# Expert weights fetched as whole 2 MB matrices into a ring of six pairs, in place of 1 MB halves into a ring of thirteen

## The chip, the core and the metric

The kernel runs on one core of a Trainium2 chip. The time is device microseconds of one execution. A core has the engines PE (matmul), DVE, ACT and POOL, the engine SP, which issues most transfers, and 16 DMA engines, over which every transfer is spread.

## The reference, cut to what matters

Two model blocks follow one another on 1024 tokens of width 1024, in float32. The first has a mixer and then a mixture of 32 experts, of which each token uses two; the change lies in these experts:

```python
def expert_block(args):
    e, rows_tok, rows_w = args
    xb = tok[rows_tok]
    a = xb @ w_gate[e]                    # (1024, 512) per expert
    u = xb @ w_up[e]                      # (1024, 512)
    y = (jax.nn.silu(a) * u) @ w_down[e]  # (512, 1024)
    return (y * rows_w[:, None].astype(y.dtype)).astype(tok.dtype)
```

The second block (band attention, pooling, a gated feed-forward) is not touched. All weights of all experts are read: 32 experts with three matrices of 2 MB are 192 MB.

## The kernel before

A table of rows per expert holds at most 88 tokens (`CAP`); experts with more get extra blocks in a loop `over`, whose body runs as often as there are such blocks, and is issued behind the 32 experts. For each expert POOL gathers its rows (L1546, three row slots), PE transposes them (`turn_rows`, L1844, eight transposes), and then multiplies with the weights, 88 rows stationary and 512 weight columns moving. Float32 products are made of three passes with split operands (`product`, L143 to L145): an operand is split in a high part, copied by ACT (L1508), and a rest, subtracted by DVE (L1514).

A weight **unit** is half a matrix: 1 MB, 8 KB per partition (`UNIT` is 2048 floats). An expert has six: two of gate, two of up, two of down (index i from 0 to 5). `UNITS` gives their order: gate and up of an expert, then down of the expert before. A gate or up half is one run of 8 KB in each partition, as partition p holds rows 8p to 8p + 7. A down half is two runs of 4 KB, since `down` puts row f*128 + p on partition p. Accordingly the hidden activation is transposed in four dense blocks of 128 columns (`turn_hidden`, L1849).

Units land in a ring of 13 slots (`RAW_SLOTS`): nine of the kernel's own and four lent by the residual's room `m.res`. Slot s has its own semaphore `raw_in[s]`. `load(engine, n)` waits until unit n - 13 has been split by DVE (`rest_done`), then issues unit n (L1502). `high` waits for the landing and for one of four split slots, `rest` follows, and PE waits for `rest_done`. Thus the order is fixed by program order on each engine and by these counts.

Before the expert loop the units are issued in three places. Unit 0 goes out during the first mixer's end (L1152), units 1 to 4 ahead of the last two stores of the normed rows in `head_norm_route` (L1158), units 5 to 12 in `route` as soon as those stores have landed (L1625). Units 13 and 14 wait for the first gather of rows to land, still in `route`; the others are issued from the expert loop's SP block (L1920). That block then waits for the last use of the lent slots, and for the count of all units split.

In the loop's PE order an expert's gate and up products are followed by the transposes of the next expert's rows, the down products of the expert before, and the transposes of the hidden rows. POOL adds each finished block of rows to the residual in HBM with a scatter (L1951), and then gathers the rows of a later expert.

Of the kernel before, what the change touches and what calls it, by code (L numbers as in the profile page):

```python
# [23 lines left out]
P = 128  # L24
SEQ = 1024
D = 1024
TT = SEQ // P
# [21 lines left out]
D_EXPERT = 512  # L49
CAP = 88  # L50
# [4 lines left out]
NL = GROUPS + EXPERTS  # L55
UNIT = 2 * D
OWN_SLOTS = 9
RAW_SLOTS = OWN_SLOTS + TT * D // UNIT
SPLIT_SLOTS = 4


# [10 lines left out]
ORDER = tuple(b % GROUPS * PER_GROUP + b // GROUPS for b in range(EXPERTS))  # L72
UNITS = _units()
# [81 lines left out]
class SplitRing:  # L155
# [15 lines left out]
    def place(self, s, use):  # L171
        return (self.first_raw if isinstance(use, int) and use == 0 else self.raw)[s]
# [905 lines left out]
def head_norm_route(nc, m, A):  # L1078
# [6 lines left out]
    with ExitStack() as mem:  # L1085
# [57 lines left out]
        @block.sync  # L1143
        def _(sp):
            for t in range(TT):
                sp.dma_start(m.res[:, t, :], A["x"][0, t * P:(t + 1) * P, :]).then_inc(m.x_in, 16)
            router.load(sp, A)
            sp.dma_start(g_col[:], A["norm2_g"].rearrange("o (p k) -> p (o k)", p=P)).then_inc(g_col_in, 16)
            sp.wait_ge(w_rest_done, KT)
            sp.dma_start(g_row, A["norm2_g"].to_broadcast([P, D])).then_inc(g_in, 16)  # L1150
            experts = ExpertSources(A)
            sp.dma_start(m.early_raw[:, 0, :], experts.source(*UNITS[0])).then_inc(m.expert_raw_in[0], 16)  # L1152
            for t in range(TT):
                if t == TT - 2:
                    sp.wait_ge(x_rest_done, TT)
                    for i in range(1, 5):
                        place = m.early_raw[:, i, :]
                        sp.dma_start(place.rearrange("p (f n) -> p f n", n=D) if UNITS[i][1] >= 4 else place,  # L1158
                                     experts.source(*UNITS[i])) \
                            .then_inc(m.expert_raw_in[i], 16)  # L1160
                sp.wait_ge(scaled_done, t + 1)
                sp.dma_start(m.hn_dram[t * P:(t + 1) * P, :], scaled[:, t % 2, :]).then_inc(stored[t % 2], 16)
                sp.dma_start(m.mixed_dram[t * P:(t + 1) * P, :], m.res[:, t, :]).then_inc(res_stored, 16)
# [289 lines left out]
class ExpertSources:  # L1453


    def __init__(self, A):
        self.gate = A["w_gate"][0].rearrange("e (p k) n -> e p (k n)", p=P)
        self.up = A["w_up"][0].rearrange("e (p k) n -> e p (k n)", p=P)
        self.down = A["w_down"][0].rearrange("e (f p) n -> e p f n", p=P)

    def source(self, b, i):

        e = ORDER[b]

        if i >= 4:
            return self.down[e, :, 2 * (i - 4):2 * (i - 3), :]
        return (self.gate, self.up)[i // 2][e, :, (i % 2) * UNIT:(i % 2 + 1) * UNIT]


class ExpertWeights(ExpertSources):  # L1470
# [1 line left out]

    FIRST = (3, 4, 5, 6, 7)

    def __init__(self, nc, m, mem, A):
        super().__init__(A)
        self.nc = nc
        own = mem.enter_context(nc.sbuf_tensor("expert_raw", [P, OWN_SLOTS, UNIT], F32))  # L1480
        order = tuple(s for s in range(OWN_SLOTS) if s not in self.FIRST)
        lent = m.res[:].rearrange("p (s h) d -> p s (h d)", h=UNIT // D)
        self.raw = [m.early_raw[:, s, :] for s in range(len(self.FIRST))] + [own[:, s, :] for s in order] + [lent[:, s, :] for s in range(RAW_SLOTS - OWN_SLOTS)]
        self.raw_in = m.expert_raw_in
# [8 lines left out]
    def place(self, s, i):  # L1493

        place = self.raw[s]
        return place.rearrange("p (f n) -> p f n", n=D) if i >= 4 else place

    def load(self, engine, n):
        if n >= RAW_SLOTS:
            engine.wait_ge(self.rest_done, n - RAW_SLOTS + 1)  # L1500
        e, i = UNITS[n]
        engine.dma_start(self.place(n % RAW_SLOTS, i), self.source(e, i)).then_inc(self.raw_in[n % RAW_SLOTS], 16)  # L1502

    def high(self, act, n):
        act.wait_ge(self.raw_in[n % RAW_SLOTS], 16 * (n // RAW_SLOTS + 1))
        if n >= SPLIT_SLOTS:
            act.wait_ge(self.used, n - SPLIT_SLOTS + 1)
        self.nc.scalar.activation(self.high_part[:, n % SPLIT_SLOTS, :], self.raw[n % RAW_SLOTS], ACT.Copy) \  # L1508
            .then_inc(self.high_done, 1)
# [40 lines left out]
def route(nc, m, A, router, weights, rows):  # L1550
# [3 lines left out]
    with ExitStack() as mem:  # L1554
# [64 lines left out]
        @block.sync  # L1619
        def _(sp):  # L1620
            for s in range(2):
                sp.wait_ge(m.norm2_stored[s], 16 * TT // 2)
            sp.wait_ge(m.mixed_residual_stored, 16 * TT)
            for n in range(len(weights.FIRST), RAW_SLOTS):
                weights.load(sp, n)  # L1625
            sp.wait_ge(rows.landed[0], 16)
            for n in range(RAW_SLOTS, RAW_SLOTS + 2):
                weights.load(sp, n)

        @block.tensor  # L1630
        def _(pe):
# [164 lines left out]
def experts(nc, m, A, weights, taken):  # L1796
# [3 lines left out]
    with ExitStack() as mem:  # L1800
# [115 lines left out]

        @block.sync
        def _(sp):
            for n in range(RAW_SLOTS + 2, len(UNITS)):
                weights.load(sp, n)  # L1920

            for s in range(OWN_SLOTS, RAW_SLOTS):
                last_use = max(range(s, N_UNITS, RAW_SLOTS))
                sp.wait_ge(weights.rest_done, last_use + 1)

            def over(j):
                e = sp.value_load(m.over_table[0:1, bass.ds(j, 1)], min_val=0, max_val=EXPERTS - 1)
                sp.wait_ge(weights.rest_done, j * 6 + N_UNITS)
                for i in range(6):
                    if i >= 4:  # L1930
                        source = weights.down[bass.ds(e, 1), :, 2 * (i - 4):2 * (i - 3), :].rearrange("o p f n -> p (o f) n")
                    else:
                        source = (weights.gate, weights.up)[i // 2][bass.ds(e, 1), :, (i % 2) * UNIT:(i % 2 + 1) * UNIT] \
                            .rearrange("o p n -> p (o n)")
                    sp.dma_start(weights.place(i, i), source).then_inc(weights.raw_in[i], 16)

            count = over_count(sp)
            over_blocks(sp, count, over)
# [121 lines left out]
        def _(act):  # L2060
# [46 lines left out]
            def over(j):  # L2107
                act.wait_ge(x_turned, j + (EXPERTS + 1))
                x_high_part(act)
                for i in range(6):  # L2110
                    act.wait_ge(weights.raw_in[i], (j + (len(range(i, N_UNITS, RAW_SLOTS)) + 1)) * 16)
# [2114 lines left out]
class Shared:  # L4226


    def __init__(self, nc, ctx):
# [21 lines left out]
        self.expert_raw_in = [self.sem(f"expert_raw_in{s}") for s in range(RAW_SLOTS)]  # L4251
# [104 lines left out]
```

## Time and profile before

| what | value |
|---|---|
| time, median of 3 runs | 2443.94 us (2440.33 to 2446.4) |
| span of the profiled execution | 2441.9 us |
| PE busy | 2320.5 us (95%) |
| DVE busy | 1759.6 us (72%) |
| ACT busy | 1142.5 us (47%) |
| POOL busy | 394.2 us (16%) |
| HBM read / written | 373.48 / 59.76 MB |

One execution is profiled; its instructions and transfers have times from the start of the span. Busy shares are means over stages with different limits, so each stage is read by itself. A DMA share of 1 means that all 16 engines are moving packets all the time; it can pass 1 as packets of one engine overlap. A transfer's time to landing counts from its issue to its last semaphore increment. Matmuls are pipelined, so a busy PE is not PE at its peak.

### The profile page before, as it was taken

How to read it: one execution, taken by the hardware profiler on the slowest of the kernel's cores; microseconds unless marked ns; L12 is line 12 of the kernel's file. 1: busy time of each engine (PE TensorE's matmuls, PEld its weight loads, DVE VectorE, ACT ScalarE, POOL GpSimd, SP SyncE). 2: the span in 40 equal slices, each digit the busy share in tenths (PEclk: the TensorE clock that was granted, in tenths of full speed). 3: DMA queues.
4: the chain of work that ended last, by engine and by line, in shares of the span. 5: the costliest groups of instructions: out<-in, count | busy, mean ns of one | idle time of the engine just before them, and what ended most of it. 6: DMA issues, size and time to landing. Idle time of an engine off the chain costs nothing. (4 is left out here: it accounts for less than half of the span.)

```text
span 2441.9 us, 28694 instructions
## 1 busy us (share of the span) xinstructions
PE 2320.5 (95%) x10892; PEld 1764.2 (72%) x10892; DVE 1759.6 (72%) x1965; ACT 1142.5 (47%) x1413; POOL 394.2 (16%) x276
## 2 busy tenths in 40 slices
PE   7999999959999999996999999999979999998998
PEld 6777476846666666664878886677868888887887
DVE  5542497368999998886874444745589999887877
ACT  4221123226777777776534435822244344333434
POOL 3020100011232222221030001200123323310000
PEclk8999999969999999998999999999989999999999
DMA  5112024269999999996333324052212222216684
GB/s 169 44 35 72 26 75 158 112 260 317 372 377 371 367 363 364 368 361 228 137 100 125 121 69 165 2 172 104 78 52 85 90 85 87 87 52 243 227 294 158
DMA packets 212561, 425.74 MB, mean 174 GB/s; under 512 B 19446, under 2 KB 124918, under 8 KB 196040
## 3 DMA queue, kind: packets, MB, share of 16 engines
q1 hardware_dynamic: 203208, 407.09, 46.9%
q0 software_dynamic: 9216, 16.81, 3.0%
q8 instruction: 88, 1.44, 0.3%
q14 instruction: 49, 0.40, 0.0%
HBM read 373.48 MB, written 59.76 MB: 177 GB/s over the span
## 5 line engine op out<-in xcount | busy, mean ns | idle before, releaser
L143 PE MATMUL up_ps<-blocks_high,up_operand_high 128*128 128x512 f32 x616 | 240.7, 391 | 3.9 <-PEq L3264 3.9
L145 PE MATMUL up_ps<-blocks_high,up_operand_rest 128*128 128x512 f32 x616 | 240.4, 390 | 0.0
L1514 DVE TENSOR_TENSOR expert_rest<-expert_early_raw,expert_high 128x2048 fp32r<-128x2048 f32 x75 | 170.8, 2290 | 22.8 <-ACT expert_high L1508 22.2
L1951 POOL DMA_INDIRECT mixed_residual<-y_rows,row_ids x32 | 104.7, 3273 | 428.2 <-DVE y_rows L1894 428.2
L1508 ACT ACTIVATE expert_high<-expert_early_raw 128x2048 fp32r<-128x2048 f32 x75 | 143.4, 1914 | 27.0 <-DMA expert_early_raw<-in_w_up_dram 11.4
L1514 DVE TENSOR_TENSOR expert_rest<-expert_raw,expert_high 128x2048 fp32r<-128x2048 f32 x60 | 136.5, 2290 | 23.0 <-ACT expert_high L1508 22.7
L3733 DVE TENSOR_TENSOR up_operand_rest<-res,up_operand_high 128x512 fp32r<-128x512 f32 x152 | 141.3, 941 | 3.4 <-ACT up_operand_high L3689 3.4
L1514 DVE TENSOR_TENSOR expert_rest<-res,expert_high 128x2048 fp32r<-128x2048 f32 x57 | 129.7, 2290 | 18.2 <-ACT expert_high L1508 17.9
L2758 DVE TENSOR_TENSOR second_op_rest<-res,second_op_high 128x512 fp32r<-128x512 f32 x98 | 74.3, 761 | 93.4 <-ACT second_op_high L2595 93.4
L144 PE MATMUL up_ps<-plain_blocks_rest,up_operand_high 128*128 128x512 f32 x352 | 137.7, 391 | 0.0
L143 PEld LDWEIGHTS up_ps<-blocks_high,up_operand_high 128*128 128x128 f32 x616 | 116.1, 189 | 28.4 <-DVE up_operand_rest L3388 4.2
L145 PEld LDWEIGHTS up_ps<-blocks_high,up_operand_rest 128*128 128x128 f32 x616 | 116.1, 188 | 24.2
L143 PE MATMUL down_ps<-down_high 128*128 128x512 f32 x308 | 121.2, 393 | 6.8 <-DVE down_rest L4115 6.7
L1508 ACT ACTIVATE expert_high<-expert_raw 128x2048 fp32r<-128x2048 f32 x60 | 114.8, 1915 | 24.5 <-DMA expert_raw<-in_w_up_dram 12.9
L144 PE MATMUL down_ps<-down_rest,down_high 128*128 128x512 f32 x308 | 120.7, 392 | 0.0
L145 PE MATMUL down_ps<-down_high,down_rest 128*128 128x512 f32 x308 | 120.5, 391 | 0.0
L1508 ACT ACTIVATE expert_high<-res 128x2048 fp32r<-128x2048 f32 x57 | 109.5, 1921 | 18.7 <-DMA res<-in_w_up_dram 7.9
L3689 ACT ACTIVATE up_operand_high<-res 128x512 fp32r<-128x512 f32 x152 | 87.2, 621 | 64.7 <-PE up_ps L145 50.2
L143 PE MATMUL expert_up_ps<-expert_high,x_high 128*88 128x512 f32 x256 | 101.5, 397 | 5.3 <-DVE expert_rest L1514 5.3
L143 PE MATMUL expert_gate_ps<-expert_high,x_high 128*88 128x512 f32 x256 | 104.2, 407 | 2.3 <-DVE x_rest L1880 2.3
L143 PE MATMUL y_ps<-expert_high,hid_high 128*88 128x512 f32 x256 | 103.0, 403 | 2.0 <-DVE y_rows L1894 2.0
L144 PE MATMUL up_ps<-mixed_blocks_rest,up_operand_high 128*128 128x512 f32 x264 | 102.7, 389 | 0.0
(495 smaller groups left out, 6101.6 us busy)
## 6 DMA issues: line engine op xcount, KB each, us to landing
expert_early_raw<-in_w_gate_dram SPq DMA_DIRECT2D x27, 1024.0 KB, 25.9
expert_early_raw<-in_w_up_dram SPq DMA_DIRECT2D x24, 1024.0 KB, 23.2
expert_early_raw<-in_w_down_dram SPq DMA_DIRECT2D x24, 1024.0 KB, 25.4
expert_raw<-in_w_down_dram SPq DMA_DIRECT2D x22, 1024.0 KB, 24.5
res<-in_w_up_dram SPq DMA_DIRECT2D x88, 256.0 KB, 4.0
expert_raw<-in_w_up_dram SPq DMA_DIRECT2D x21, 1024.0 KB, 24.6
res<-in_w_gate_dram SPq DMA_DIRECT2D x20, 1024.0 KB, 25.7
res<-gated_products SPq DMA_DIRECT2D x77, 256.0 KB, 3.1
```

What stands on the lines that cost most here:

```text
L143: nc.tensor.matmul(out, w_high, x_high, start=start, stop=False, skip_group_check=goes_on)
L144: nc.tensor.matmul(out, w_high, x_rest, start=False, stop=False, skip_group_check=goes_on)
L145: return nc.tensor.matmul(out, w_rest, x_high, start=False, stop=stop, skip_group_check=goes_on)
L1508: self.nc.scalar.activation(self.high_part[:, n % SPLIT_SLOTS, :], self.raw[n % RAW_SLOTS], ACT.Copy) \
L1514: self.nc.vector.tensor_tensor(self.rest_part[:, s, :], self.raw[n % RAW_SLOTS], self.high_part[:, s, :].bitcast(F32), ALU.subtract).then_ ...
L1951: pool.indirect_dma_start(m.mixed_dram, bass.IndirectOffsetOnAxis(ap=ids, axis=0), y[:, s, :], None, bounds_check=SEQ - 1, oob_is_err=Fals ...
L2758: nc.vector.tensor_tensor(op_rest[:, n % SLOTS], operand(f, name), op_high[:, n % SLOTS].bitcast(F32), ALU.subtract) \
L3689: nc.scalar.activation(op_high[:, n % SLOTS], operand(n), ACT.Copy).then_inc(high_done, 1)
L3733: nc.vector.tensor_tensor(op_rest[:, n % SLOTS], operand(n), op_high[:, n % SLOTS].bitcast(F32), ALU.subtract) \
```

## The change

A matrix is now fetched by one transfer of 2 MB, 16 KB in a row per partition. For that, partition p holds rows 4p to 4p + 3 of a down matrix, and the hidden activation is transposed by taking every fourth column. The units stay what they are for the splits and products. The ring has six pairs of slots (12 MB) with one semaphore each; a pair is loaded once both its units have been split six pairs earlier. Only the very first matrix still comes as two halves, the first of them with a semaphore of its own. Ahead of the last two stores of normed rows now 5 MB are issued, in `route` 6 MB, and every other pair from the expert loop behind its wait for the first gather. The wait for the lent slots at the loop's end is dropped.

```diff
-RAW_SLOTS = OWN_SLOTS + TT * D // UNIT
+RAW_SLOTS = 12
+RAW_PAIRS = RAW_SLOTS // 2
...
-            sp.dma_start(m.early_raw[:, 0, :], experts.source(*UNITS[0])).then_inc(m.expert_raw_in[0], 16)
+            sp.dma_start(m.early_raw[:, 0, :], experts.source(0)[:, 0:UNIT]).then_inc(m.expert_first_in, 16)
...
-                    for i in range(1, 5):
-                        place = m.early_raw[:, i, :]
-                        sp.dma_start(place.rearrange("p (f n) -> p f n", n=D) if UNITS[i][1] >= 4 else place,
-                                     experts.source(*UNITS[i])) \
-                            .then_inc(m.expert_raw_in[i], 16)
+                    sp.dma_start(m.early_raw[:, 1, :], experts.source(0)[:, UNIT:2 * UNIT]).then_inc(m.expert_raw_in[0], 16)
+                    for q in range(1, len(ExpertWeights.FIRST) // 2):
+                        place = m.early_raw[:, 2 * q:2 * q + 2, :].rearrange("p s d -> p (s d)")
+                        sp.dma_start(place, experts.source(q)).then_inc(m.expert_raw_in[q], 16)
...
-        self.down = A["w_down"][0].rearrange("e (f p) n -> e p f n", p=P)
+        self.down = A["w_down"][0].rearrange("e (p j) n -> e p (j n)", p=P)
+        self.matrices = (self.gate, self.up, self.down)
...
+    def source(self, q):
+
+        b, i = UNITS[2 * q]
+        return self.matrices[i // 2][ORDER[b]]
...
-    FIRST = (3, 4, 5, 6, 7)
+    FIRST = (3, 4, 5, 6, 7, 8)
...
-    def load(self, engine, n):
-        if n >= RAW_SLOTS:
-            engine.wait_ge(self.rest_done, n - RAW_SLOTS + 1)
-        e, i = UNITS[n]
-        engine.dma_start(self.place(n % RAW_SLOTS, i), self.source(e, i)).then_inc(self.raw_in[n % RAW_SLOTS], 16)
+    def load(self, engine, q):
+        if q >= RAW_PAIRS:
+            engine.wait_ge(self.rest_done, 2 * (q - RAW_PAIRS) + 2)
+        engine.dma_start(self.pair[q % RAW_PAIRS], self.source(q)).then_inc(self.raw_in[q % RAW_PAIRS], 16)
 
     def high(self, act, n):
-        act.wait_ge(self.raw_in[n % RAW_SLOTS], 16 * (n // RAW_SLOTS + 1))
+        if n == 0:
+            act.wait_ge(self.first_in, 16)
+        else:
+            act.wait_ge(self.raw_in[n // 2 % RAW_PAIRS], 16 * (n // RAW_SLOTS + 1))
...
-            for n in range(len(weights.FIRST), RAW_SLOTS):
-                weights.load(sp, n)
-            sp.wait_ge(rows.landed[0], 16)
-            for n in range(RAW_SLOTS, RAW_SLOTS + 2):
-                weights.load(sp, n)
+            for q in range(len(weights.FIRST) // 2, RAW_PAIRS):
+                weights.load(sp, q)
...
-                last = nc.tensor.transpose(ps_hid[:, f, 0:CAP], hid[:, f * P:(f + 1) * P], m.ident[0:CAP, 0:CAP])
+                last = nc.tensor.transpose(ps_hid[:, f, 0:CAP], hid[:, f:D_EXPERT:FE], m.ident[0:CAP, 0:CAP])
...
-            for n in range(RAW_SLOTS + 2, len(UNITS)):
-                weights.load(sp, n)
-
-            for s in range(OWN_SLOTS, RAW_SLOTS):
-                last_use = max(range(s, N_UNITS, RAW_SLOTS))
-                sp.wait_ge(weights.rest_done, last_use + 1)
+            sp.wait_ge(rows_in[0], 16)
+            for q in range(RAW_PAIRS, N_UNITS // 2):
+                weights.load(sp, q)
```

## Rows read from the trace of the kernel before

**Rows 1.** The page, part 2: busy tenths in 40 slices of 61 us.

```profile
PE   7999999959999999996999999999979999998998
DMA  5112024269999999996333324052212222216684
```

**Rows 2.** Busy time by stage; (x) counts instructions, last DMA share and GB/s.

```profile
core 0: us, PE busy (x) PEld busy (x) DVE busy (x) ACT busy (x) POOL busy (x), PEclk, DMA share, GB/s
600.00:900.00 300.00, 300.00 (x1432) 204.40 (x1431) 273.83 (x172) 231.34 (x171) 81.00 (x34) 1.00 1.02 372
980.00:1120.00 140.00, 133.97 (x627) 88.71 (x625) 121.62 (x75) 100.54 (x75) 37.49 (x14) 1.00 0.92 330
```

**Rows 3.** L1502's waiters, whole and from 920; ACT's, SP's waits (us, times).

```profile
  ACT expert_high L1508: 48.0, 46
...
DMA to landing us min/median/max: 24.3/28.0/33.2
...
  DMA expert_raw<-in_w_up_dram: 12.9, 7
...
SPq L1502 <- DVE expert_rest L1514: 378.2, 150, 7.9
```

**Rows 4.** Timeline of PE, transposes L1844: start us, us, what.

```profile
700.69 0.77 PE L1844 MATMUL x_ps<-ident,rows 88*128 88x88 f32 x8
...
929.51 0.77 PE L1844 MATMUL x_ps<-ident,rows 88*128 88x88 f32 x8
...
982.34 0.77 PE L1844 MATMUL x_ps<-ident,rows 88*128 88x88 f32 x8
...
1095.98 0.77 PE L1844 MATMUL x_ps<-ident,rows 88*128 88x88 f32 x8
```

**Rows 5.** DMA of two quiet stretches, 523 to 527.8 and 528 to 535 us.

```profile
DMA packets 484, 2.03 MB, mean 423 GB/s; under 512 B 32, under 2 KB 32, under 8 KB 440
...
q1 hardware_dynamic: 484, 2.03, 103.9%
...
DMA packets 376, 2.69 MB, mean 384 GB/s; under 512 B 48, under 2 KB 48, under 8 KB 48
...
q1 hardware_dynamic: 376, 2.69, 92.3%
```

**Rows 6.** DMA from 600 to 800, from 900 to 1100; landings of L1546.

```profile
q1 hardware_dynamic: 12222, 69.18, 90.1%
...
rows<-normed_rows,row_ids POOLq DMA_INDIRECT x11, 12.1
...
q1 hardware_dynamic: 12079, 67.04, 88.9%
...
DMA to landing us min/median/max: 5.8/12.7/15.2
```

**Rows 7.** Timeline of SP's issues (x is their count); then two stages as in rows 2.

```profile
576.85 2.69 SPq L1502 DMA_DIRECT2D res<-in_w_gate_dram  x2
...
583.17 2.55 SPq L1502 DMA_DIRECT2D res<-in_w_up_dram  x2
...
568.00:576.00 8.00, 8.00 (x33) 5.32 (x32) 4.83 (x3) 5.40 (x4) 0.00 (x0) 0.91 0.59 194
500.00:504.00 4.00, 3.86 (x31) 3.13 (x29) 1.30 (x2) 0.04 (x1) 0.00 (x0) 1.00 0.00 0
```

**Rows 8.** The page, part 5; then loads of PE, ns min/median/max.

```profile
L1514 DVE TENSOR_TENSOR expert_rest<-expert_early_raw,expert_high 128x2048 fp32r<-128x2048 f32 x75 | 170.8, 2290 | 22.8 <-ACT expert_high L1508 22.2
L1508 ACT ACTIVATE expert_high<-expert_early_raw 128x2048 fp32r<-128x2048 f32 x75 | 143.4, 1914 | 27.0 <-DMA expert_early_raw<-in_w_up_dram 11.4
...
L1219 PEld LDWEIGHTS norm_ps<-ident,res x64: 185/193/207, 422.4 to 504.8; 128*128 128x128 f32 x64
...
L2056 PEld LDWEIGHTS x_ps<-ident,norm_gamma_cols x8: 139/141/143, 1130.4 to 1131.1; 128*128 128x128 f32 x8
```

**Rows 9.** Timeline of POOL: a gather of rows.

```profile
679.07 1.39 POOL L1546 DMA_INDIRECT rows<-normed_rows,row_ids  x1 [0.30 <-issue]
```

More of the change, by code:

```diff
@@ L1458, in __init__ @@
         self.up = A["w_up"][0].rearrange("e (p k) n -> e p (k n)", p=P)
-        self.down = A["w_down"][0].rearrange("e (f p) n -> e p f n", p=P)
[L1461 to L1467, printed above, removed]
+        self.down = A["w_down"][0].rearrange("e (p j) n -> e p (j n)", p=P)
[3 more added lines that the diff above has]
+        return self.matrices[i // 2][ORDER[b]]
 class ExpertWeights(ExpertSources):
-    FIRST = (3, 4, 5, 6, 7)
+    FIRST = (3, 4, 5, 6, 7, 8)
     def __init__(self, nc, m, mem, A):
@@ L1480, in __init__ @@
         own = mem.enter_context(nc.sbuf_tensor("expert_raw", [P, OWN_SLOTS, UNIT], F32))
-        order = tuple(s for s in range(OWN_SLOTS) if s not in self.FIRST)
         lent = m.res[:].rearrange("p (s h) d -> p s (h d)", h=UNIT // D)
-        self.raw = [m.early_raw[:, s, :] for s in range(len(self.FIRST))] + [own[:, s, :] for s in order] + [lent[:, s, :] for s in range(RAW_SLOTS - OWN_SLOTS)]
-        self.raw_in = m.expert_raw_in
+        pairs = [m.early_raw[:, s:s + 2, :] for s in range(0, len(self.FIRST), 2)] + [own[:, 0:2, :], lent[:, 0:2, :], lent[:, 2:4, :]]
+        assert len(pairs) == RAW_PAIRS
+        self.pair = [pair.rearrange("p s d -> p (s d)") for pair in pairs]
+        self.raw = [pair[:, s, :] for pair in pairs for s in range(2)]
+        self.first_in, self.raw_in = m.expert_first_in, m.expert_raw_in
         self.high_done = m.sem("expert_high_done")
@@ L1491, in add_parts @@
         self.rest_part = mem.enter_context(nc.sbuf_tensor("expert_rest", [P, SPLIT_SLOTS, UNIT], F32R))
-    def place(self, s, i):
-        place = self.raw[s]
-        return place.rearrange("p (f n) -> p f n", n=D) if i >= 4 else place
-    def load(self, engine, n):
-        if n >= RAW_SLOTS:
-            engine.wait_ge(self.rest_done, n - RAW_SLOTS + 1)
-        e, i = UNITS[n]
-        engine.dma_start(self.place(n % RAW_SLOTS, i), self.source(e, i)).then_inc(self.raw_in[n % RAW_SLOTS], 16)
+    def load(self, engine, q):
+        if q >= RAW_PAIRS:
+            engine.wait_ge(self.rest_done, 2 * (q - RAW_PAIRS) + 2)
+        engine.dma_start(self.pair[q % RAW_PAIRS], self.source(q)).then_inc(self.raw_in[q % RAW_PAIRS], 16)
     def high(self, act, n):
-        act.wait_ge(self.raw_in[n % RAW_SLOTS], 16 * (n // RAW_SLOTS + 1))
+        if n == 0:
+            act.wait_ge(self.first_in, 16)
+        else:
+            act.wait_ge(self.raw_in[n // 2 % RAW_PAIRS], 16 * (n // RAW_SLOTS + 1))
         if n >= SPLIT_SLOTS:
@@ L1928, in over @@
                 sp.wait_ge(weights.rest_done, j * 6 + N_UNITS)
[L1929 to L1935, printed above, removed]
+                for q in range(3):
+                    source = weights.matrices[q][bass.ds(e, 1), :, :].rearrange("o p n -> p (o n)")
+                    sp.dma_start(weights.pair[q], source).then_inc(weights.raw_in[q], 16)
             count = over_count(sp)
@@ L2110, in over @@
                 for i in range(6):
-                    act.wait_ge(weights.raw_in[i], (j + (len(range(i, N_UNITS, RAW_SLOTS)) + 1)) * 16)
+                    act.wait_ge(weights.raw_in[i // 2], (j + (len(range(i // 2, N_UNITS // 2, RAW_PAIRS)) + 1)) * 16)
                     if i == 4:
@@ L4250, in __init__ @@
         self.x_in = self.sem("x_in")
-        self.expert_raw_in = [self.sem(f"expert_raw_in{s}") for s in range(RAW_SLOTS)]
+        self.expert_first_in = self.sem("expert_first_in")
+        self.expert_raw_in = [self.sem(f"expert_raw_in{s}") for s in range(RAW_PAIRS)]
         self.consts_set = self.sem("consts_set")
```

## The prediction

> **What bounds the kernel now.** I read the page's forty slices first. The stretch from slice 10 to slice 18, about 600 to 1100 us, is the only one in which the DMA engines and PE are full at once [rows 1]; it is the expert loop, and the change touches little else. So the question is which of the two sets its end. The table by stage answers: from 600 to 900 us PE is busy all the time, and the 16 DMA engines are at a share of 1.02; from 980 to 1120 PE is idle for 140 - 134 = 6.0 us while the DMA is still full [rows 2]. The waits give the releaser: ACT's split of a weight unit (L1508) waits 48.0 us in 46 places for weights that have not landed, and all of it lies behind 920 us: the nine rows of that stretch, of which the first stands in rows 3, sum to 48.1 [rows 3]. PE's transposes of an expert's rows (L1844), one group of eight per expert, give the pace: thirteen experts from 700.69 to 929.51, 17.6 us each, while PE sets it, and from 982.34 to 1095.98 six, 18.9 us each, while the transfers set it [rows 4]. The transfers can't hold 17.6 us at any time; PE lives from 600 to 920 on the weights that were fetched ahead, and when that lead is eaten it falls to the transfers' pace: in the late part a 1 MB transfer lands 24 to 33 us after its issue [rows 3], as long as the ring can look ahead.
>
> This gives a floor for any faster fetch. From 929.51 us nine experts at 17.6 us would end at 1087.9; the ninth transposes at 1095.98, so 8.1 us are to be had there, and some 0.5 behind it: **-8.6 us**, and no more, however fast the weights come.
>
> **The change part by part.** The sum is made on the profiled execution, whose span is 2441.9 us; the median of the runs is 2443.94, 2 us above, and the result is put on the median.
>
> *Longer contiguous pieces.* A gate or up half is now 8 KB per partition, a down half two pieces of 4 KB; after the change every piece is 16 KB. Two quiet stretches show what a piece's length is worth. Nearly all 4 KB (523 to 527.8 us): a share of 103.9% of 16 engines in 4.8 us for 2.03 MB, so 39.3 ns of engine time per kB, 39.5 without the 44 packets of 8 KB. All 8 KB (528 to 535): 92.3% in 7 us for 2.69 MB, 38.4 ns per kB [rows 5]. The difference of 1.1 ns per kB is a fixed cost of about 9 ns per piece. A 16 KB piece would then take 37.85 ns per kB: 1.4% less for gate and up, 4.2% less for down, 2.4% over the three. In the loop the weights' queue holds 88.9% of the engines' time [rows 6], so 2.1% of 18.9 us, 0.40 us per expert. A share above 100% says that packets overlap and that part of the fixed cost is hidden already, so I take three quarters, 0.31 us. From 583 us on the queue never runs dry, 170 MB are still to come then, 28.3 experts: **-8.8 us** at the last landing. Bounds: 0 (all of it hidden), and far more than the floor if the stretch of the loop goes with the number of pieces (second rival).
>
> *Ring of six pairs.* At a count k of split units the old ring has issued 13 + k MB, the new one 12 + 2 floor(k/2): 1 or 2 MB less. The old ring starts its unit 22 (k = 10) at 576.85 and unit 24 (k = 12) at 583.17; the new one may start 20 and 21 at 576.85 and 22 only at 583.17 [rows 7]. The queue has holes there, 568 to 576 us is at a share of 0.59 [rows 7], so what is issued later is served later, and behind that it is full to the end: the last landing moves by 1 to 2 MB at 18.9 / 6 = 3.15 us, 3.1 to 6.3 us. I take 5.5, near the two units that rows 7 show: **+5.5 us**.
>
> *Whole pairs land.* Each first half now waits for its second. While the queue is full this costs no rate: four to five pairs are always outstanding, and a pair's two splits take 1.9 us on ACT and 2.3 us on DVE each [rows 8] against 6.3 us between landings. At the end it costs: a unit that lands alone is ready 1.9 + 2.3 = 4.2 us later, the second half of a pair one DVE split (2.3 us) behind that, of which PE's work on the first half covers a little: **+1.9 us**, bounds 0 and 2.9 (a unit's 17.6 / 6 on PE).
>
> *Fewer issues, moved issues.* 192 weight transfers become 97 instructions on SP; SP waits 378 us for DVE's splits in this stretch [rows 3], so it is late for nobody: 0. Ahead of the routing 5 MB are issued instead of 4 MB in front of the last stores of the normed rows; 1 MB is 2.5 us at the 423 GB/s of the quiet stretch [rows 5], and from 500 to 504 us the DMA moves nothing [rows 7], which hides it: 0; uncovered it would be 2.5. The loads behind the first gather wait for the same gather as before: 0. The wait for the lent slots at the loop's end falls into a later wait for the same count: 0.
>
> *Strided transposes of the hidden rows.* Each loads every fourth column. The strided load of L1219 takes 193 ns, the dense one of L2056 141 [rows 8]. If all of the difference showed it were 4 x 52 ns x 32 = 6.7 us. PE's idle of 6.0 us in the late part [rows 2] hides nearly all of it while the transfers set the end, so 0; with that cover gone 6.7.
>
> **Sum:** -8.8 + 5.5 + 1.9 = -1.4 us, so 2442.5. With the bounds of the pieces, the ring and the pairs the wrong way +9.2; the right way, the floor.
>
> **Rivals.** *First, the ring alone (slower).* The fixed cost per piece is hidden in full, or a 16 KB run is cut into the old pieces, which is also the case that the change doesn't do what it says. Then 5.5 + 1.9 = +7.4 us, 2451.3. It decides from a saving below 0.05 us per expert. For it: a share of 103.9% with 4 KB pieces. Against it: the quiet rows still differ by 2.9%.
>
> *Second, PE sets the end (faster).* In the loop a kB of weights takes 90.1% of 16 engines over 200 us for 69.18 MB, 41.7 ns [rows 6], where the quiet stretches would make 38.8: a stretch of 2.9 ns, which comes with the gathers and scatters. If it goes with the number of pieces, 24 in place of 64 per engine and expert, it shrinks by 1.8 ns per kB, 4.3% of the queue's share or 0.7 us per expert; with the 0.31 that is 28 us, more than the floor: -8.6, 2435.3. Against it: the stretch is as well explained by bytes that share the same engines. The Trainium skill, "DMA: Bandwidth & Descriptors", section "Measured", has one more road to this result: 1 MB alone at 341 GB/s and 16 MB at 425, so a larger transfer pays its fixed part less often. By its fit of 2.0 us plus the bytes at 436 GB/s, an estimate from that page gives 4.4 us per MB for 1 MB and 3.4 for 2 MB, and PE would set the end. The trace doesn't agree for transfers that are queued behind one another: at 1 MB each the quiet stretch already moves 423 GB/s [rows 5].
>
> *Third, the rows come late (slower).* A gather of rows lands 5.8 us after its issue at best, 12.1 us in the loop and 12.7 over all [rows 6]. If its packets take turns with the weights' pieces, the 6.3 to 6.9 us more are 26 to 29 turns behind pieces of 0.24 us on average (8 KB at 0.315 and 4 KB at 0.162); behind 16 KB pieces of 0.62 us the same turns are 16 to 18 us, and the gather lands after 22 to 24 us. The gather issued at 679.07 is for the transposes at 700.69 [rows 9, 4], 21.6 us; the loop back to the next such gather spans two experts, and the transfers' slower pace adds 2 x 1.3 us, so it decides from 24.2 us on. At 25 us it costs 0.4 us per expert, 11 us in 28: 2455. Against it: if the engines share by bytes, nothing changes. The Trainium skill, same page, section "Queues, rings and completion order", says that an engine goes round its queues packet by packet; that speaks for this rival, and the trace's doubling of the gather's time in the loop agrees without telling packets from bytes.
>
> **How the numbers follow.** About 0.3%, 7.3 us, is what a measurement of this kernel can tell from no change. Forecast, 2437 to 2450: 0.55. Ring alone, 2449 to 2453: 0.18, half of it beyond 7.3 us. PE sets the end: 0.15, most of it beyond. Late rows, 2451 to 2470: 0.12. Faster 0.12, same 0.65, slower 0.23. The range reaches from near the floor to the late rows' 2455.
>
> **What would show it.** Pieces: engine time per kB in a quiet stretch at 37.9 instead of 38.4 to 39.5. Ring: the queue's last hole ends some 6 us later than now, and ACT's waits for weights begin before 920 us. Sum: the first wait of SP behind the loop and the last expert's output within 4 us of their places now. Late rows: PE's transposes L1844 waiting for a transfer of rows, gathers landing after 22 us or more. Second rival: no waits of ACT for weights at all and 17.6 us per expert to the end. The forecast is wrong if the transposes' pace in the late part is not between 18.4 and 18.9 us.

## The result, and the profile after

The changed kernel takes **2449.91 us** (median of 5 runs, 2448.38 to 2450.93) against 2443.22 for the kernel before beside it: a ratio of **1.0027, 95% interval 1.0016 to 1.0038**, so it is slower by 6.6 us (3.9 to 9.3). The forecast was 2442.5. The span of the profiled execution is 2449.1 us against 2441.9.

The forty slices of the page of the changed kernel, part 2, answer to [rows 1]. The picture is the same; the expert loop is still the stretch in which PE and DMA are full at once.

```profile
PE   7999999959999999996999999999979999998998
DMA  5112024269999999996433424052212222216684
```

The table by stage of the changed kernel (as in [rows 2]):

```profile
core 0: us, PE busy (x) PEld busy (x) DVE busy (x) ACT busy (x) POOL busy (x), PEclk, DMA share, GB/s
600.00:900.00 300.00, 300.00 (x1423) 206.57 (x1422) 268.88 (x167) 227.38 (x169) 85.06 (x34) 1.00 1.01 371
900.00:980.00 80.00, 77.56 (x360) 52.23 (x359) 67.80 (x45) 55.16 (x43) 18.84 (x8) 1.00 1.00 364
980.00:1120.00 140.00, 135.73 (x623) 90.26 (x622) 120.38 (x76) 100.54 (x77) 36.38 (x14) 1.00 0.92 338
```

All transfers together move 371 GB/s in the long stretch, where they moved 372: longer pieces have not made the loop's fetch faster. PE now loses 80 - 77.56 = 2.4 us between 900 and 980 and 4.3 between 980 and 1120. Before it lost nothing in the first of these; the same row of the kernel before:

```profile
900.00:980.00 80.00, 80.00 (x381) 54.45 (x380) 70.87 (x45) 59.84 (x46) 20.42 (x9) 1.00 1.01 366
```

The groups of transposes show the same as pace. Here are two windows on PE's transposes of an expert's rows in the changed kernel (eight instructions a group; first and last start in us):

```profile
L1838 PE MATMUL x_ps<-ident,rows x144: 237/239/241, 594.0 to 896.0; 88*128 88x88 f32 x144
...
L1838 PE MATMUL x_ps<-ident,rows x88: 237/239/241, 913.2 to 1102.9; 88*128 88x88 f32 x88
```

The last transpose of a group starts 0.54 us after its first, so 17 turns take 302 - 0.54 us, 17.73 each, and the last ten 18.92 each. Before it was 17.6 while PE set the pace and 18.9 at the end [rows 4]. PE thus waits for weights from expert 21 or so on, four experts earlier than before; the loop's end is late by that, and by what the last pair adds.

The issues of pairs (L1496) from 900 us on, who waited for them and how long they took to land, then all of them (as in [rows 3]):

```profile
  ACT expert_high L1505: 54.0, 31
...
DMA to landing us min/median/max: 26.0/30.1/32.5
...
  ACT expert_high L1505: 76.9, 44
...
DMA to landing us min/median/max: 7.4/26.0/32.5
```

Before, all of ACT's waits for weights lay behind 920 us. Here 15.0 us of them, 9 waits, lie between 580 and 905.

### The profile page after: what moved, and what is told of

Same layout as the page of the kernel before. It is cut to its first block and busy times, and to the rows that moved or that the text cites. A ratio compares the mean times of both kernels' runs of the same rounds, so it can differ in the third digit from the quotient of the medians.

```text
span 2449.1 us, 28597 instructions
## 1 busy us (share of the span) xinstructions
PE 2327.9 (95%) x10892; PEld 1772.0 (72%) x10892; DVE 1757.3 (72%) x1965; ACT 1137.5 (46%) x1413; POOL 403.3 (16%) x276
## 5 line engine op out<-in xcount | busy, mean ns | idle before, releaser
L1511 DVE TENSOR_TENSOR expert_rest<-expert_early_raw,expert_high 128x2048 fp32r<-128x2048 f32 x96 | 218.9, 2289 | 37.9 <-ACT expert_high L1505 37.4
L1505 ACT ACTIVATE expert_high<-expert_early_raw 128x2048 fp32r<-128x2048 f32 x96 | 183.2, 1912 | 49.3 <-DMA expert_early_raw<-in_w_down_dram 18.9
L1511 DVE TENSOR_TENSOR expert_rest<-res,expert_high 128x2048 fp32r<-128x2048 f32 x64 | 146.3, 2289 | 24.0 <-ACT expert_high L1505 23.6
L1505 ACT ACTIVATE expert_high<-res 128x2048 fp32r<-128x2048 f32 x64 | 122.7, 1918 | 32.0 <-DMA res<-in_w_down_dram 18.9
L144 PE MATMUL proj_ps<-hT_high,proj_w_high 128*128 128x512 f32 x256 | 102.2, 399 | 0.0
L145 PE MATMUL expert_gate_ps<-expert_rest,x_high 128*88 128x512 f32 x256 | 101.9, 398 | 0.0
```

The source lines that it names most:

```text
L144: nc.tensor.matmul(out, w_high, x_high, start=start, stop=False, skip_group_check=goes_on)
L145: nc.tensor.matmul(out, w_high, x_rest, start=False, stop=False, skip_group_check=goes_on)
L1511: self.nc.vector.tensor_tensor(self.rest_part[:, s, :], self.raw[n % RAW_SLOTS], self.high_part[:, s, :].bitcast(F32), ALU.subtract).then_ ...
```

## The experiments

**Which part of the change costs what.** Four kernels undo or do one part alone.

*The ring alone:* the kernel before with eleven slots.

```diff
-RAW_SLOTS = OWN_SLOTS + TT * D // UNIT
+RAW_SLOTS = OWN_SLOTS + TT * D // UNIT - 2
```

> The kernel before with eleven raw slots instead of thirteen, all else as it was: halves of 1 MB with their own semaphores, old piece lengths. It is the ring's step alone (the whole-pair gate holds a transfer back by one unit more than a ring of twelve halves would, so eleven halves stand for six pairs). If the last weights' landing is late by as many transfers as the ring is short, as the prediction has it (two units fewer than 13, at 3.1 us a unit, times the share that the end sees), the time is 2447 to 2449 against 2443 for the kernel before. If the ring is long enough and the change's loss comes only from whole matrices landing together, 2442 to 2444. If the ring did more than that (starved stretches inside the loop), over 2451, with PE's idle time before expert 21 grown.

Measured: 2447.85 us against 2442.49, ratio 1.0025 (1.0014 to 1.0036): +5.4 us by the medians, +6.1 by the ratio. The ring's step alone makes a loss of about the size of the whole change's.

*Longer pieces alone:* the kernel before with down's rows dealt in fours, so that all pieces are 8 KB.

```diff
-        self.down = A["w_down"][0].rearrange("e (f p) n -> e p f n", p=P)
+        self.down = A["w_down"][0].rearrange("e (p j) n -> e p (j n)", p=P)
...
-                last = nc.tensor.transpose(ps_hid[:, f, 0:CAP], hid[:, f * P:(f + 1) * P], m.ident[0:CAP, 0:CAP])
+                last = nc.tensor.transpose(ps_hid[:, f, 0:CAP], hid[:, f:D_EXPERT:FE], m.ident[0:CAP, 0:CAP])
```

> The kernel before with down's rows dealt in fours and nothing else: thirteen halves of 1 MB as before, the halves of down now in pieces of 8 KB instead of 4 KB, the hidden rows turned from every fourth column. By the prediction's step on pieces, two down halves of 64 packets each per expert at 159 ns become two of 32 at 309 ns: in a quiet queue 0.29 us less for each expert, so 2442.5 less 8 where the saving stays, about 2436 (PE then sets the end, with 4 us of strided transposes). If the saving is gone beside the rows' traffic, the weights land as before or at most 1 or 2 us earlier, and the time is 2441 to 2445; the strided transposes are hidden by the wait for weights behind expert 25.

Measured: 2441.26 us against 2443.65, ratio 0.9993 (0.9983 to 1.0002): -1.7 us, not told from no change; by the interval at most 4 of the expected 8 us are there. The strided transposes don't hide a larger saving: weights still set the end, as the last split begins when the last half lands. The timeline of ACT of this kernel (start, us, what, idle time ahead and its releaser):

```profile
1112.88 1.93 ACT L1506 ACTIVATE expert_high<-res 128x2048 fp32r<-128x2048 f32 x1 [0.56 <-DMA res<-in_w_down_dram]
```

*Halves in the new ring:* the change, but each matrix asked for as two halves with a semaphore each, both behind the pair's wait.

```diff
-            engine.wait_ge(self.rest_done, 2 * (q - RAW_PAIRS) + 2)
-        engine.dma_start(self.pair[q % RAW_PAIRS], self.source(q)).then_inc(self.raw_in[q % RAW_PAIRS], 16)
+            engine.wait_ge(self.rest_done, n // 2 * 2 - RAW_SLOTS + 2)
+        e, i = UNITS[n]
+        engine.dma_start(self.place(n % RAW_SLOTS, i), self.source(e, i)).then_inc(self.raw_in[n % RAW_SLOTS], 16)
```

> The change with one part undone: each 2 MB matrix is asked for as two transfers of 1 MB with a semaphore each (8 KB pieces for gate, up and down, since down's rows stay dealt in fours), both released by the same wait as the pair was, in the same twelve slots. If the pieces' length saves nothing beside the rows' traffic and the loss at the end comes partly from two units becoming ready at once, which ACT and DVE must then split back to back (the last half ready 8.4 us after its landing, against 5.1 before), the time is 2445 to 2447, about 4 us under the change's 2449.9, and the last half is ready some 5 us after it lands. If the landing of whole pairs costs the 1.9 us of the prediction, about 2448. If 16 KB pieces do save the forecast 0.3 us an expert in the loop and something else takes it back, halves would lose that saving and come out at 2452 or more.

Measured: 2447.3 us against 2442.49, ratio 1.0015 (1.0006 to 1.0024). Against the run before it, this is the ring of six pairs, with the moved issues, at 8 KB a piece: 1.0015 - 0.9993 is 5.4 us. Against the change, it is whole pairs of 16 KB a piece: 1.0027 - 1.0015 is 2.9 us. Each of these differences is uncertain by some 3 us.

Where the 2.9 us lie is seen in the start of the last splits on ACT, which begin when the last weights land. First the timeline of ACT of the kernel with halves, then of the changed kernel:

```profile
1115.57 1.92 ACT L1506 ACTIVATE expert_high<-res 128x2048 fp32r<-128x2048 f32 x1 [0.55 <-DMA res<-in_w_down_dram]
1118.04 1.93 ACT L1506 ACTIVATE expert_high<-res 128x2048 fp32r<-128x2048 f32 x1 [0.55 <-DMA res<-in_w_down_dram]
```

```profile
1118.78 1.93 ACT L1505 ACTIVATE expert_high<-res 128x2048 fp32r<-128x2048 f32 x1 [0.65 <-DMA res<-in_w_down_dram]
1120.98 1.94 ACT L1505 ACTIVATE expert_high<-res 128x2048 fp32r<-128x2048 f32 x1 [0.27 <-PE expert_up_ps L146]
```

The last weights land 0.7 us apart, with the longer pieces the later, so these bring nothing there. But the last split begins at 1118.04 with halves and at 1120.98 with pairs. The timeline of DVE of the changed kernel shows what follows:

```profile
1117.09 6.68 DVE L1511 TENSOR_TENSOR expert_rest<-res,expert_high 128x2048 fp32r<-128x2048 f32 x3
1123.69 0.68 DVE L1868 TENSOR_TENSOR expert_hid<-gate_act,expert_up_ps 88x512 f32<-88x512 f32 x1
1124.29 2.28 DVE L1511 TENSOR_TENSOR expert_rest<-res,expert_high 128x2048 fp32r<-128x2048 f32 x1
```

Three splits run back to back, as the two last pairs landed 5 us apart, and the last half is ready at 1126.57, 7.8 us after its landing. In the kernel before, the last half's split on ACT starts at 1115.43 and DVE's ends at 1119.97, 4.6 us after the landing; with halves it is 4.6 us as well. The last splits of the kernel before, on ACT and on DVE:

```profile
1115.43 1.92 ACT L1508 ACTIVATE expert_high<-res 128x2048 fp32r<-128x2048 f32 x1 [0.58 <-DMA res<-in_w_down_dram]
1117.69 2.28 DVE L1514 TENSOR_TENSOR expert_rest<-res,expert_high 128x2048 fp32r<-128x2048 f32 x1
```

So the change can be followed at the last landing, in one execution of each kernel: 1115.43 before, 1112.88 with longer pieces alone (-2.6), 1118.04 with the ring of pairs as well (+5.2), 1118.78 with whole pairs (+0.7). From there on the last half is ready 3.2 us later than before. Together that is 6.6 us.

*Dense transposes:* the change with the hidden rows turned from neighbouring columns.

```diff
-                last = nc.tensor.transpose(ps_hid[:, f, 0:CAP], hid[:, f:D_EXPERT:FE], m.ident[0:CAP, 0:CAP])
+                last = nc.tensor.transpose(ps_hid[:, f, 0:CAP], hid[:, f * P:(f + 1) * P], m.ident[0:CAP, 0:CAP])
```

> The changed kernel with the hidden rows turned from 128 neighbouring columns instead of every fourth one, as the kernel before did (the hidden columns then don't go with the order of down's rows, so its output differs). If the strided transposes are hidden by PE's later wait for weights, as the prediction has it, the time is within 1 us of 2449.9, while PE's turns up to expert 21 come 0.12 us earlier with each expert. If they lie on the path, 4 us less: 2446.

Measured: 2448.31 us, ratio 1.0026 (1.0017 to 1.0036), beside 1.0027 for the change. The strided transposes cost nothing at the end. They do cost PE 0.13 us an expert while it sets the pace: from 590 to 896 us the dense kernel turns an expert in 17.60 us, the change in 17.73.

**Where the pieces' saving went.** The transfers were made the bound of the whole loop, by a shortened loop in which PE and DVE do less; this in the kernel before, in the change, and in both with the rows' traffic left out.

```diff
-                last = product(nc, out[0:CAP, :], (x_high[:, k, :], x_rest[:, k, :]), weights.parts(s, kk * D_EXPERT),
+                last = two_passes(nc, out[0:CAP, :], (x_high[:, k, :], x_rest[:, k, :]), weights.parts(s, kk * D_EXPERT),
...
-        self.nc.vector.tensor_tensor(self.rest_part[:, s, :], self.raw[n % RAW_SLOTS],
+        self.nc.vector.tensor_tensor(self.rest_part[:, s, 0:P], self.raw[n % RAW_SLOTS][:, 0:P],
```

```diff
+            nc.gpsimd.memset(idx[:], NOWHERE).then_inc(nowhere_set, 1)
...
-                taken.take(pool, b % R, ids_of(b))
+                taken.take(pool, b % R, idx[:])
...
-                put_rows(pool, b % S, ids_of(b))
+                put_rows(pool, b % S, idx[:])
```

The shortened loop of the kernel before:

> The kernel before with one of the three product passes of the experts left out (weight rest times row high part) and DVE's subtraction cut to 128 columns, so that neither PE nor DVE can set the loop's pace and the transfers do from the first expert to the last. It is the yardstick for the next run: 18.6 to 18.8 us per expert (PE's transposes of the rows give it), the queue never dry behind 600 us.

of the change:

> The changed kernel with the same parts left out. Theory A (what the long pieces save is taken back by the rows' gathers and scatters, whose turns cost more beside long pieces): the pace is that of the run before within 0.1 us per expert. Theory B (the pieces do save 0.3 us per expert in the loop, and the changed kernel loses it again in the ring and in ACT and DVE, which get two units at once): 0.25 to 0.4 us per expert faster than the run before.

of the kernel before without rows:

> As the first, and from the fourth expert on no row is gathered and none is scattered (a list of indices out of bounds in place of the real one), so the weights have the DMA engines nearly alone. Both theories: 14.9 to 15.1 us per expert, six units at 2.48 to 2.53 us.

of the change without rows:

> The changed kernel, the same parts left out and no rows moved. Both theories: the pieces save 0.3 us per expert here, 14.6 to 14.7 us, three pairs at 4.88 us. If the saving is missing here too, neither theory holds and the ring of pairs starves the queue.

Measured, with one run each: 2433.7, 2435.19, 2326.11 and 2324.62 us. What counts is the pace. In the order of the four, PE's transposes of rows again; then, for each, the weights' queue from 800 to 980 us (packets, MB, share of 16 engines):

```profile
L1851 PE MATMUL x_ps<-ident,rows x192: 237/239/241, 653.6 to 1084.5; 88*128 88x88 f32 x192
```

```profile
L1845 PE MATMUL x_ps<-ident,rows x192: 237/239/296, 658.8 to 1090.5; 88*128 88x88 f32 x192
```

```profile
L1852 PE MATMUL x_ps<-ident,rows x88: 237/239/242, 830.2 to 983.2; 88*128 88x88 f32 x88
```

```profile
L1846 PE MATMUL x_ps<-ident,rows x88: 237/239/241, 834.2 to 983.3; 88*128 88x88 f32 x88
```

```profile
q1 hardware_dynamic: 10725, 60.55, 88.5%
```

```profile
q1 hardware_dynamic: 4209, 61.28, 88.6%
```

```profile
q1 hardware_dynamic: 13184, 74.16, 100.8%
```

```profile
q1 hardware_dynamic: 5220, 76.02, 99.7%
```

With rows, 23 turns at (430.9 - 0.54)/23 = **18.71** us in the kernel before and **18.75** in the change. Without rows, ten at **15.25** and **14.86**. So the pieces do save 0.39 us an expert, close to the 0.40 that the prediction had before its cut to three quarters, as long as nothing else moves. Beside the rows they save nothing, to within 0.1 us: the rows' price is 3.46 us an expert in the old way and 3.89 in the new. In the 180 us shown the changed loop's queue does move 1.2% more beside the rows, but from 600 to 1080 us only 0.6% (163.83 against 162.85 MB); without rows it is 2.5%.

In engine time (share x 180 us x 16, over the MB) the weights take 39.1 and 37.8 ns per kB without rows, 42.1 and 41.6 with them. So the rows stretch the weights' own packets by 3.0 ns per kB in the old way and 3.8 in the new. Over 6.29 MB on 16 engines the difference is 0.3 us an expert, most of the 0.43 by which the rows' price grows. The rows' own packets take no more time than before: from 600 to 800 us they hold 11.7% of the engines in the full kernel before and 11.5% in the changed one.

In the shortened loop of the change PE and its loads also wait for gathered rows, which the prediction's third rival names (in the loop of the kernel before only the loads do, 3.7 us):

```profile
  PEld x_ps L1845: 17.7, 9
  PE x_ps L1845: 12.1, 6
```

These waits don't set the pace there. From 650 us on each pair lands 30.0 us or more after its issue, and at some 6.2 us a pair that means about five pairs outstanding all the time: the weights' queue never runs short.

*Which rows.* The same shortened loops with the scatters emptied and the gathers kept:

```diff
-                put_rows(pool, b % S, ids_of(b))
+                put_rows(pool, b % S, idx[:])
```

> The shortened loop of the kernel before with the scatters emptied from the first expert on (their rows name no token) and the gathers kept. With both kinds of rows an expert took 18.71 us, with neither 15.25. If the adding of rows in memory is the dearer half (327 ns a packet against 159 to 165 for a gathered one), the loop falls to 16.2 to 16.6; if both cost the same, 17.0.

> The shortened loop of the changed kernel with the scatters emptied and the gathers kept: 18.75 us with both kinds, 14.86 with neither. If the scatters' adding rows take the saving of 16 KB pieces back, this loop is again 0.3 us or more under the one of the kernel before with its scatters emptied. If the gathers take it, the two are even here too; if both share in it, about 0.2 us under it.

The same rows of the two kernels (the first on the kernel before):

```profile
L1852 PE MATMUL x_ps<-ident,rows x192: 237/239/242, 646.3 to 1058.4; 88*128 88x88 f32 x192
```

```profile
L1846 PE MATMUL x_ps<-ident,rows x192: 237/239/295, 650.1 to 1059.3; 88*128 88x88 f32 x192
```

17.89 and 17.77 us an expert (2400.84 and 2400.68 us). Neither expected price came: in the kernel before the gathers alone cost 2.6 us an expert, three quarters of the rows' price, and the scatters only 0.8. Of the pieces' 0.39 us the gathers leave 0.13 here, and 0.07 over the last ten turns (17.81 and 17.74). So the gathers take most of the saving back; how the rest divides isn't told by one run each.

**Uneven queues.** A weight unit counts as landed when its semaphore has all 16 increments, so the slowest part of the transfer decides. Of the 88 rows of a block 64 name a token on average (1024 tokens, two experts each, over 32), and these stand first. This edit puts rank r at row 4*(r mod 22) + r div 22:

```diff
-            nc.vector.tensor_tensor(at_row[:].rearrange("p s t c -> p (s t) c"),
-                                    r_of[:].rearrange("p s t -> p (s t)").unsqueeze(2).to_broadcast(pairs + [CAP]),
-                                    router.count[:].unsqueeze(1).to_broadcast(pairs + [CAP]), ALU.is_equal)
+            quarter = CAP // 4
+            for a in range(4):
+                nc.vector.tensor_tensor(at_row[:].rearrange("p s t c -> p (s t) c")[:, :, a:CAP:4],
+                                        r_of[:].rearrange("p s t -> p (s t)").unsqueeze(2).to_broadcast(pairs + [quarter]),
+                                        router.count[:, a * quarter:(a + 1) * quarter].unsqueeze(1).to_broadcast(pairs + [quarter]),
+                                        ALU.is_equal)
```

> The kernel before, with the rows of a block put at other places: rank r stands at row 4*(r mod 22) + r div 22 instead of row r, so the rows that are really moved (about 62 of 88, the rest name no token) are no longer the first ones of the block but three of every four. All results stay the same. Theory of uneven rows: a gather or scatter deals its 88 rows to the 16 queues in contiguous runs, so the first queues carry all the rows' traffic and the last ones none; the weights' landing waits for the most loaded queue, and that is why the rows take 3.5 to 3.9 us an expert. Then the spread loop is paced by PE to the end and the time is 2434 to 2438. Theory of dealt rows: rows go to the queues in turn already; then the spread makes it uneven (three of four queues loaded) and the time grows, to 2448 or more. Theory of plain contention: the rows' price doesn't depend on which queue carries them: 2442 to 2444.

> The changed kernel with the same new places of the rows (rank r at row 4*(r mod 22) + r div 22). Uneven rows in contiguous runs: queues are even, the 16 KB pieces' saving appears in the landings, and the time falls to 2436 to 2441 (PE sets the end; the strided transposes add up to 3.5 us there). Rows dealt in turn already: the most loaded queue gets more, 2455 or more. Plain contention: 2449 to 2451.

Measured: **2433.33** us on the kernel before, ratio 0.9962 (0.9949 to 0.9976), and **2435.16** on the change, 0.9973 (0.9961 to 0.9984). The rows' place matters more than anything in the change: 9 us on the kernel before, 13 us on the changed one (1.0027 - 0.9973). The table by stage and the transposes of the spread kernel before:

```profile
600.00:900.00 300.00, 300.00 (x1433) 204.46 (x1432) 273.77 (x171) 231.49 (x171) 81.05 (x34) 1.00 1.03 381
980.00:1120.00 140.00, 138.03 (x656) 93.73 (x653) 121.00 (x76) 100.27 (x75) 32.88 (x14) 1.00 0.88 319
```

```profile
L1847 PE MATMUL x_ps<-ident,rows x232: 237/239/240, 596.1 to 1089.5; 88*128 88x88 f32 x116
```

28 turns at 17.60 us: PE sets the pace to the end. All transfers together move 381 GB/s instead of 372 [rows 2], and PE's idle time in the late part is 2.0 us, behind 1110 and in a single wait, for the output rows and not for weights. The spread change turns at 17.73 (591.4 to 1088.4, 28 turns); there the strided transposes are on the path.

The shortened loops with spread rows:

> The shortened loop of the kernel before (the products' pass over the weights' low parts left out, DVE's subtraction cut to 128 columns, so that the transfers set the pace; its output differs for that), now with a block's rows spread over its 88 places. Unspread it turned an expert each 18.71 us, and 15.25 with the rows' traffic left out. If the rows' price in queue time is mostly that the first ten or so of 16 queues carry all of it, an expert now takes 15.25 plus the even share: some 125 packets of 4 KB an expert at 254 ns over 16 queues, 2.0 us, so 17.0 to 17.4. If spreading helped the full kernel in another way (rows landing earlier, say), it stays at 18.5 to 18.8.

> The shortened loop of the changed kernel (same parts left out) with the rows spread. Unspread 18.75 us an expert, 14.86 without rows. If the saving of 16 KB pieces (0.39 us an expert without rows) is lost because the most loaded queue, not the mean one, sets the landing, the even queues give it back: 0.3 to 0.4 us under the spread loop of the kernel before. If it is lost to the rows' packets as such (a row's packet waits for a whole 16 KB packet, and the memory serves both), the two spread loops take the same time within 0.1 us.

Measured: 18.32 us an expert (648.0 to 1069.8, 23 turns; 2416.29 us) and 18.38 (652.7 to 1075.9; 2420.97 us). Both are 0.4 us faster than unspread, less than a third of what I had expected, and the two ways of fetching are still even: the rows' places are one part of the rows' price, but not what took the pieces' saving. The 0.4 us suffices for the full kernel, since the weights start with a lead. Estimated from these paces, the lead shrinks by 18.71 - 17.6 = 1.1 us an expert unspread, and ACT's first wait for weights comes at expert 22 or so [rows 3, 4], so the lead is some 24 us; at 18.32 - 17.6 = 0.7 us an expert that lasts for all 32. The Trainium skill, "DMA: Bandwidth & Descriptors", section "Why a DMA increments its semaphore by 16 and not by 1", says that on trn2 some direct copies generated in software put the partition count over 16, rounded up, on each engine. The gain here would agree with such runs of neighbours for the indirect copies of this kernel; no run here shows the queues one by one, so that even queues are the reason is argued and not shown.

*A version from the parts:* spread rows, whole pairs, but down dealt as before (4 KB pieces) and dense transposes.

```diff
-        self.down = A["w_down"][0].rearrange("e (p j) n -> e p (j n)", p=P)
+        self.down = A["w_down"][0].rearrange("e (f p) n -> e p f n", p=P)
```

> A candidate: whole 2 MB pairs in a ring of six and spread rows, but down's rows dealt in the old order (4 KB pieces for down, dense transposes of the hidden rows). With the queues even the landings are early enough, so PE sets the end, and the strided transposes are on the path there: 0.12 us an expert times 32 less than the spread change's 2435.2, 2431 to 2432. If the 4 KB pieces make the weights late again, 2436 or more.

Measured: 2431.91 us, ratio 0.9962 (0.9948 to 0.9975). By the spread it beats the kernel before and the changed one, and so does the spread kernel before, by as much (0.9962 both).

## Why the prediction was wrong, point by point

The time of 2449.91 us lies within the forecast's 2437 to 2450, but that is the width of the span and luck: the sum had the change faster by 1.4 us, and it is slower by 6.6.

- **What bounds the kernel** held. Behind 920 us the weights set the pace; the spread kernel, in which they no longer do, gains 9.3 us by its ratio (5.9 to 12.5), and the floor was -8.6.
- **Longer contiguous pieces, -8.8 us: the step that failed.** The quiet price was right. The weights' queue of the changed kernel in 5 quiet us from 520, then in the loop from 600 to 800 us:

```profile
DMA packets 151, 2.16 MB, mean 433 GB/s; under 512 B 19, under 2 KB 19, under 8 KB 19
...
q1 hardware_dynamic: 151, 2.16, 101.0%
...
q1 hardware_dynamic: 4705, 68.52, 89.0%
```

  Quiet, 1.01 x 5 us x 16 over 2.16 MB is 37.4 ns per kB, where I had said 37.85. In the loop 0.89 x 200 us x 16 over 68.52 MB is **41.6**, and before it was 41.7 [rows 6]. I took the quiet saving, scaled it by the queue's share and let it stand beside the rows. The rows' price grew with the pieces instead, by 0.43 us an expert, which is all that the pieces saved. At 8 KB for down it measured -1.7 us; from 8 to 16 KB the last landing came no earlier. The late pace, which was to lie between 18.4 and 18.9 us, is 18.92, no faster than before.
- **Ring of six pairs, +5.5 us**, held: +5.4 between the kernels with twelve gated halves and thirteen free ones, both at 8 KB a piece (uncertain by some 3 us, so that 5.4 and 5.5 are this close is luck), and the last weights land 5.2 us later. Its mechanism was seen where it was forecast. SP's issues of pairs, timeline of the changed kernel:

```profile
L1496 SPq DMA_DIRECT2D res<-in_w_down_dram x1: 328/328/328, 575.7 to 575.7; - x1
L1496 SPq DMA_DIRECT2D res<-in_w_gate_dram x1: 328/328/328, 582.0 to 582.0; - x1
```

  Units 20 and 21 go out at 575.7 and unit 22 at 582.0, where the old ring had unit 22 out at 576.85 [rows 7]. With nothing from the pieces to set against it, the loss began at expert 21.
- **Whole pairs land, +1.9 us**, had the right mechanism and seems somewhat small: 2.9 us by the ratios (uncertain by some 3), 3.2 by the last half's 7.8 us from landing to ready against 4.6. The bound of 2.9 counted one DVE split behind the other; the two last pairs' splits queue up together. The four to five pairs outstanding held late in the loop (30.1 us to landing at some 6.3 us a pair), not at its start, where a pair lands 7.4 us after its issue; what that costs no run shows by itself.
- **Fewer issues, moved issues, 0**, showed nothing against it: eleven slots alone, without the moved issues, cost the same 5.4 us. **Strided transposes, 0**: held, 1.0026 against 1.0027, hidden behind PE's waits as said; where PE sets the pace they cost 0.13 us an expert, less than the 0.21 (6.7 us over 32) that I had put for them uncovered.
- With the measured sizes the sum is -1.7 + 5.4 + 2.9 = 6.6 us, the time measured; the three come from ratios that form a chain, so that the sum agrees says nothing more.
- **Rivals.** The first had the size, +7.4, and the wrong reasons: the cost per piece is not hidden when the queue is alone (0.39 us an expert), and the pieces are not cut (4705 packets in the loop where there were 12222 [rows 6]). The second fell: the stretch that comes with the rows doesn't shrink with the number of pieces, 37.8 to 41.6 ns per kB with few, 39.1 to 42.1 with many. Nor did larger transfers as such gain much: queued behind one another, 2 MB transfers move 433 GB/s in the quiet stretch and 1 MB transfers 423 [rows 5]. The third was right in its direction and in the full kernel didn't reach its point of decision. The gathers (L1543) of the changed kernel, who waited for them and their landings:

```profile
  PEld x_ps L1838: 2.4, 1
...
DMA to landing us min/median/max: 5.8/18.2/19.3
```

  The median went from 12.7 us [rows 6] to 18.2, as turns behind longer pieces would have it, but not to 22 or 24, and 24.2 was needed. It is the pieces, or the 2 MB transfers, and not the ring: with 8 KB pieces it is 13.0 us in the old ring and 13.3 in the new one. That one wait is for the first block. The Trainium skill, "DMA: Bandwidth & Descriptors", section "Queues, rings and completion order", has an engine go round its queues packet by packet, which agrees in direction.

What stays open is why the rows' price grows just by what the longer pieces save, and why the rows stretch longer packets more for each byte. The runs show both, and the first with the rows spread too, but no run here follows one queue's turns.

## What to carry to other kernels

A saving per transfer that was read in a quiet stretch is not a saving in a loop where another queue shares the engines: price it there, from the engine time per byte of the loop, or take it at zero, while the price of a shorter ring was paid in full here. Make the bounding resource the bound of a shortened loop, with and without the traffic beside it, before building on such a saving. And where a transfer waits for the last of many queues, look at how the other traffic is dealt over them: spreading the valid rows over their list was worth 9 us here, more than any change of the big transfers.

## What the runs showed of the hardware that was not expected

- An indirect gather of some 64 rows of 4 KB, 0.26 MB, costs the weights' stream 2.6 us an expert, though the same bytes at the 423 GB/s of the quiet stretch [rows 5] would be 0.6 us; the adding scatter of as many rows costs 0.8 us more.
- Moving the valid rows from the first places of a block to three of every four raised the rate of all transfers in the loop from 372 to 381 GB/s in the full kernel, and cut 0.4 us an expert where the transfers set the pace.
- With pieces of 16 KB in the neighbour queue, in 2 MB transfers, a gather lands 18.2 us after its issue in the median; with pieces of 4 and 8 KB it was 12.7, with 8 KB alone 13.0.
